# Aligned ring slots, earlier exponentials and two one-off weight buffers in a hybrid Mamba-2, latent-attention and mixture-of-experts layer

## The chip, the cores and the metric

The kernel runs on one core of a Trainium2 chip. The metric is the device time in microseconds of one execution; a measurement gives the median of several runs. Lower is better.

## What is computed

One layer of a trunk, for 256 tokens of width 1024, all in float32. A front part (RMSNorm, one input projection, a Mamba-2 mixer, a latent attention, gates, an output projection) gives the residual stream `x`. Behind it stands a mixture of 32 experts, of which each token uses four:

```python
def moe(h, w_router, b_router, w_gate_up, b_gate_up, w_down, b_down):
    logits = h @ w_router + b_router
    top_vals, top_idx = lax.top_k(logits, TOP_K)          # 4 of 32
    gates = jax.nn.softmax(top_vals, axis=-1)
    ...
    gu = xb @ w_gate_up[e] + b_gate_up[e]                 # 1024 x 2048
    glu = jnp.minimum(gu[..., :EXPERT_FF], SWIGLU_LIMIT)
    lin = jnp.clip(gu[..., EXPERT_FF:], -SWIGLU_LIMIT, SWIGLU_LIMIT)
    act = glu * jax.nn.sigmoid(SWIGLU_ALPHA * glu) * (lin + 1.0)
    return act @ w_down[e] + b_down[e]                    # 1024 x 1024
```

The weights of one expert are 12 MB, those of all 32 are 384 MB, and every expert's weights are read once.

## The kernel before

**Weights.** Every large weight comes from HBM in loads of at most 1024 KB (128 partitions x 8 KB, `SLOT` = 2048 floats a partition). The front part has 39 of them (`FRONT_SLOTS`), which go round through the six slots of the tile `raw`. The experts have 384 loads, 12 each: eight of `w_gate_up`, four of `w_down`. They go round through a ring of `RING` = 16 slots: the six of `raw` and ten more of `raw_more`, which lies where the front's `arena` lay. `place(n)` gives the slot of load n, `ring_slot(n)` its address; each slot has a semaphore, `raw_in`. `raw` is the first tile that is allocated, `raw_more` comes behind some forty small ones; the program's allocator places `raw` at byte 16,512 of a partition (64 x 256 + 128) and `raw_more` at byte 89,376 (349 x 256 + 32).

**Order of an expert.** The experts are taken in groups of `GE` = 4. Load numbers n count within a group: the first `HALF` = 4 are the first half of the group's first expert's `w_gate_up`, then `EJ` = 12 an expert: j = 0 to 3 the second half of `w_gate_up`, 4 and 5 half of `w_down`, 6 to 9 the first half of the next expert's `w_gate_up`, 10 and 11 the rest of `w_down`.

**The SP queue** (`block.sync`) issues all weight loads, in an order written out by hand. Near the end of the front it issues loads 0 to 9 (into `raw_more`, once the attention no longer needs the arena), the last two front loads, and then loads 10 to 15 into the slots of `raw`, each when the front's products have read what lay there. Then it waits for `routed`, reads a register and enters its loop, in which `rest_of_group` and `start_of_group` wait for `w_free` ahead of each load: load n of group G needs a count of 48 G + n + 1. `w_free` starts at 16 and TensorE adds one for each slot that it has used, so that load n waits until slot n - 16 is done.

**Routing and the first expert.** VectorE takes the top four (`choose`), finds each token's place in its experts (`place_tokens`), writes the `pick` matrices and then the load count that becomes `routed`. It waits for the exponentials of ScalarE (`top_exp`), normalises the gates and writes them into `give[:, GE - 1]` (`give_ready`). ScalarE, after `normalised(1)`, copies the eight gathered blocks (`gathered(k, 0)`, L719), and then takes the exponentials (L775). TensorE gathers the tokens of the first group by matmuls (`gather(k)`, L1529) into two banks in turn, `px[0]` and `px[1]`, and runs the first four slots between them (`first_half_slot(0, -1, j)`, L1542). Ahead of the fourth slot it transposes `give[:, GE - 1]` into the bank `px[0]` (L1604), for which it needs `give_ready` 1 and the copy of the last gathered block (`x_out` 8). Then it waits for `g_out`, reads the register and enters the loop, whose `turn` begins with two more transposes (L1580) and goes on with slot 4.

The other engines' work in the loop: ScalarE brings the sums out of PSUM (L726) and takes the sigmoid (L730), VectorE adds the biases and clamps (L1161 on) and adds the scattered results to `resid` (L1143).

Of the kernel before, what the change touches and what calls it, by code (L numbers as in the profile page):

```python
# [23 lines left out]
P = 128  # L24
# [3 lines left out]
KD = D // P  # L28
# [33 lines left out]
GE = 4  # L62
# [4 lines left out]
SLOT = 2048  # L67
RAW = 6
RING = 16
EJ = 12  # L70


# [3 lines left out]
HALF = 4  # L76
# [10 lines left out]
NF = len(FRONT_SLOTS)  # L87
# [33 lines left out]
def build(nc, x, w_in, w_q_up, w_kv_up, w_ssd_out, w_mla_out, w_o, w_router, w_gate_up, w_down,  # L121
# [4 lines left out]
    with ExitStack() as ctx:  # L126
        def sb(name, shape, dt=F32, where=ctx):
            return where.enter_context(nc.sbuf_tensor(name, shape, dt))

        def sem(name):  # L130
            return ctx.enter_context(nc.semaphore(name))


        raw = sb("raw", [P, RAW, SLOT])
        resid = sb("resid", [P, TT, D])
        gffn = sb("gffn", [P, KD])
# [46 lines left out]
        def carve(n, start=None):  # L183
            a = at[0] if start is None else start
            if start is None:
                at[0] += n
            return arena[:, a:a + n], a
# [8 lines left out]
        btok, _ = carve(2 * P)  # L196
        assert at[0] >= (RING - RAW) * SLOT
        hT_, hT_at = carve(2048)
# [38 lines left out]
        front.close()  # L237


        raw_more = sb("raw_more", [P, RING - RAW, SLOT])  # L240
        x2n = sb("x2n", [P, TT, D])
        x_ = sb("x_", [P, TT * D])
        give = sb("give", [P, GE, TT, P])
# [27 lines left out]
        small_in = sem("small_in")  # L271
        late_in = sem("late_in")
        raw_in = [sem(f"raw_in{r}") for r in range(RING)]
        filled = sem("filled")
        emptied = {"act": sem("emptied_act"), "dve": sem("emptied_dve")}
        consts = sem("consts")
# [52 lines left out]
        w_free = sem("w_free")  # L329
# [21 lines left out]
        def product(eng, name):  # L351

            eng.wait_ge(filled, INDEX[name] + 1)
            return bank(name)
# [5 lines left out]
        def front_slot(n):  # L360
            _, _, kk, _, cols, _ = FRONT_SLOTS[n]
            return raw[:, n % RAW, 0:kk * cols].rearrange("p (k n) -> p k n", k=kk)
# [4 lines left out]
        def nth(i, j, last=False):  # L367
            return HALF + EJ * i + j - (HALF if last else 0) if i >= 0 else j - 6

        def place(n):  # L370

            return (n + RAW) % RING

        def ring_slot(n):

            r = place(n)
            return raw[:, r, :] if r < RAW else raw_more[:, r - RAW, :]

# [3 lines left out]
        @block.sync  # L382
        def _(sp_):
            for t in range(TT):
                sp_.dma_start(resid[:, t, :], x[P * t:P * t + P, :]).then_inc(x_in[t], 16)
            def front_load(n):

                name, k0, kk, c0, cols, _ = FRONT_SLOTS[n]
                if n >= RAW:
                    sp_.wait_ge(filled, INDEX[FRONT_SLOTS[n - RAW][5]] + 1)  # L390
                src = weights[name].rearrange("(k p) n -> p k n", p=P)[:, k0:k0 + kk, c0:c0 + cols]
                sp_.dma_start(front_slot(n), src).then_inc(raw_in[n % RAW], 16)

            def load_slot(e, n):

                i, j = (n - HALF) // EJ, (n - HALF) % EJ
                if n < HALF:
                    src = w_gate_up[e, n]
                elif i == GE - 1 and j in range(6, 10):
                    src = w_gate_up[next_of(e), j - 6]  # L400
                elif j < 4:
                    src = w_gate_up[e + i, HALF + j]
                elif 6 <= j < 10:
                    src = w_gate_up[e + i + 1, j - 6]
                else:
                    src = w_down[e + i, j - 4 if j < 6 else j - 8]
                sp_.dma_start(ring_slot(n), src).then_inc(raw_in[place(n)], 16)  # L407

            def next_of(e):

                return 0 if isinstance(e, int) and e == EXPERTS - GE else e + GE

            def rest_of_group(G, e, ns=range(RING, HALF + GE * EJ)):
                for n in ns:
                    sp_.wait_ge(w_free, G * (GE * EJ) + n + 1)
                    load_slot(e, n)

            def start_of_group(G, e):
                for n in range(HALF, RING):
                    sp_.wait_ge(w_free, G * (GE * EJ) + n + 1)  # L420
                    load_slot(e, n)


            for n in range(NF - 2):
                front_load(n)
            sp_.wait_ge(filled, INDEX["O5"] + 1)
            for n in range(RING - RAW):
                load_slot(0, n)
            for n in range(NF - 2, NF):
                front_load(n)  # L430
            for m in range(NF - RAW, NF):
                sp_.wait_ge(filled, INDEX[FRONT_SLOTS[m][5]] + 1)
                load_slot(0, RING - RAW + m % RAW)
            sp_.wait_ge(routed, 1)
            runs = sp_.value_load(loadi[0:1, 1:2], min_val=0, max_val=PASSES * EXPERTS)
            with sp_.Fori(0, PASSES) as b:
                with sp_.If(runs > b * EXPERTS):
                    with sp_.Fori(0, NG - 1) as g:
                        rest_of_group(b * NG + g, g * GE)
                        start_of_group(b * NG + g + 1, g * GE + GE)  # L440
                    G, e, skipped = b * NG + NG - 1, EXPERTS - GE, nth(GE - 1, 6)
                    rest_of_group(G, e, range(RING, skipped))
                    with sp_.If(runs > b * EXPERTS + EXPERTS):
                        rest_of_group(G, e, range(skipped, HALF + GE * EJ))
                        start_of_group(b * NG + NG, 0)
                    with sp_.Else():
                        for j in (10, 11):
                            n = nth(GE - 1, j, last=True)
                            sp_.wait_ge(w_free, G * (GE * EJ) + n + 1)
                            sp_.dma_start(ring_slot(n), w_down[EXPERTS - 1, j - 8]).then_inc(raw_in[place(n)], 16)  # L450
            for t in range(TT):
                sp_.wait_ge(y_added, runs * 4 + 4 + 2 * t + 2)
                sp_.dma_start(out[P * t:P * t + P, :], resid[:, t, :]).then_inc(stored, 16)
            sp_.wait_ge(stored, 16 * TT)
# [94 lines left out]
        def _(act):  # L549
# [35 lines left out]
            for n in range(4):  # L585
                t, part = n % 2, n // 2
                src = product(act, f"lat{n}")
# [24 lines left out]
            for n in range(6):  # L612
                src = product(act, f"xbc{n}").rearrange("p (c t) -> p c t", c=2)
# [35 lines left out]
            for n in range(8):  # L649
                t = n // 4  # L650
                src = product(act, f"acumb{n}")
# [10 lines left out]
            for n in range(6):  # L662
                src = product(act, f"qT{n}").rearrange("p (h t) -> p h t", h=4)
# [14 lines left out]
            for n in range(6):  # L678
                src = product(act, f"kT{n}").rearrange("p (h t) -> p h t", h=4)
# [32 lines left out]
            for n in range(4):  # L712
                t, h = n % 2, n // 2
                src = product(act, f"mT{n}").rearrange("p (k t) -> p k t", k=4)
                act.activation(mT[:, 4 * h:4 * h + 4, P * t:P * t + P], src, ACT.Copy).then_inc(emptied["act"], 1)
            def gathered(k, G):

                act.wait_ge(x_filled, G * KD + k + 1)
                act.activation(xT[:, k, :, :].rearrange("p i s -> p (i s)"), px[k % 2][:, 0:GE * CAP],  # L719
                               ACT.Copy, scale=gffn[:, k:k + 1]).then_inc(x_out, 1)  # L720
# [47 lines left out]
            root(1)  # L768
            normalised(1)

            for k in range(KD):
                gathered(k, 0)
            act.wait_ge(top_done, 2)
            for t in range(TT):
                act.activation(tg[:, t, 0:4], top[:, t, 0:4], ACT.Exp, bias=tg[:, t, 4:5],  # L775
                               accum_out=tg[:, t, 5:6]).then_inc(top_exp, 1)
            act.wait_ge(g_filled, 1)
            act.activation(giveT[:, GE - 1, :], psm[:, 0:TOKENS], ACT.Copy).then_inc(g_out, 1)
            act.wait_ge(routed, 1)
# [22 lines left out]
            with act.Fori(0, PASSES) as b:  # L802
                with act.If(runs > b * EXPERTS):
                    with act.Fori(0, NG) as g:
                        G = b * NG + g
# [10 lines left out]
        def _(dve):  # L816
# [175 lines left out]
            def score_max(n):  # L992

                j, _, hs = SCORES[n]
                src = product(dve, f"S{n}")[:, 0:hs * P * (j + 1)].rearrange("p (h k) -> p h k", h=hs)
                settle(dve.tensor_reduce(nmax[:, n, 0:hs], src, AX.X, ALU.max))
                dve.tensor_scalar(nmax[:, n, 0:hs], nmax[:, n, 0:hs], -SCALE, None, ALU.mult).then_inc(max_done, 1)
# [214 lines left out]
        def _(pe):  # L1212
# [42 lines left out]
            for s in range(3):  # L1255
                for half in range(2):
                    n = 2 * s + half
# [118 lines left out]
            for n in range(6):  # L1376
                t, part = n % 2, n // 2
                o = begin(f"qT{n}")
                for k in range(4):
                    src = qb[:, t, 4 * part + k, 0:NOPE] if part < 2 else qr[:, t, P * k:P * k + P]  # L1380
# [4 lines left out]
            for n in range(6):  # L1385
                t, part = n % 2, n // 2
                o = begin(f"kT{n}")
                for k in range(4):
                    src = kv[:, t, 4 * part + k, 0:NOPE] if part < 2 else kr[:, t, 2 * k:2 * k + 2, :].rearrange("p h n -> p (h n)")
# [142 lines left out]
            def slot_landed(G, n):  # L1532

                before = sum(1 for m in range(NF) if m % RAW == place(n))
                pe.wait_ge(raw_in[place(n)], G * (GE * EJ // RING * 16) + 16 * (before + n // RING + 1))

            def gate_up_chunk(i, n, k, hf):

# [111 lines left out]
            with pe.Fori(0, PASSES) as b:  # L1650
                with pe.If(runs > b * EXPERTS):
                    with pe.Fori(0, NG) as g:
                        G = b * NG + g
# [63 lines left out]
```

## Time and profile before

| | us |
|---|---|
| median of three runs | 1301.79 (1301.11 to 1302.73) |
| the profiled execution's own time | 1299.74 |
| span of the profile (first to last instruction) | 1298.0 |

| engine | busy us | share of the span |
|---|---|---|
| TensorE, matmuls | 1221.3 | 94% |
| TensorE, weight loads | 493.3 | 38% |
| VectorE | 370.2 | 29% |
| ScalarE | 229.4 | 18% |
| GpSimd | 53.0 | 4% |
| queue of SP, share of 16 DMA engines | | 84.0% |

The mean granted TensorE clock is 0.995. All times are microseconds from the span's start. Matmuls are pipelined and their ends modelled, so a TensorE that is busy all the time need not be at its peak. A DMA share of 1 says that the sixteen DMA engines were at work all the time.

### The profile page before, as it was taken

How to read it: one execution, taken by the hardware profiler on the slowest of the kernel's cores; microseconds unless marked ns; L12 is line 12 of the kernel's file. 1: busy time of each engine (PE TensorE's matmuls, PEld its weight loads, DVE VectorE, ACT ScalarE, POOL GpSimd, SP SyncE). 2: the span in 40 equal slices, each digit the busy share in tenths (PEclk: the TensorE clock that was granted, in tenths of full speed). 3: DMA queues.
4: the chain of work that ended last, by engine and by line, in shares of the span. 5: the costliest groups of instructions: out<-in, count | busy, mean ns of one | idle time of the engine just before them, and what ended most of it. 6: DMA issues, size and time to landing. Idle time of an engine off the chain costs nothing.

```text
span 1298.0 us, 14496 instructions
## 1 busy us (share of the span) xinstructions
PE 1221.3 (94%) x5145; PEld 493.3 (38%) x5145; DVE 370.2 (29%) x792; ACT 229.4 (18%) x472; POOL 53.0 (4%) x51
## 2 busy tenths in 40 slices
PE   7999989999989999999999999988999999999887
PEld 4854457554523343343233223322422332233222
DVE  1521754221232223322222221322222232223222
ACT  1213225211221121121112001110210121011011
POOL 1001750000000000000000000000000000000000
PEclk9999999999989999999999999999999999999999
DMA  8435330348379999999999999999999999999996
GB/s 280 167 133 186 106 129 10 121 172 346 130 273 421 421 419 421 421 421 422 421 422 420 421 421 422 420 422 420 422 420 422 421 421 421 422 422 421 420 421 288
DMA packets 78139, 444.86 MB, mean 343 GB/s; under 512 B 8800, under 2 KB 11232, under 8 KB 28960
## 3 DMA queue, kind: packets, MB, share of 16 engines
q1 hardware_dynamic: 75568, 443.64, 84.0%
q10 hardware_dynamic: 2544, 0.87, 0.3%
q8 instruction: 15, 0.25, 0.1%
q14 instruction: 12, 0.10, 0.0%
HBM read 443.44 MB, written 1.05 MB: 342 GB/s over the span
## 4 chain that ended last, share of the span: by engine, by line
PE 49%; DMA 24%; SPq 23%; issue 2%; DVE 2%; ACT 1%; DVEq 0%
SPq L407 22%; PE bank L1242 14%; PE bank L1542 12%; DMA raw<-in_w_down 10%; DMA raw_more<-in_w_gate_up 9%; PE bank L1564 6%; DMA raw<-in_w_gate_up 4%; PE bank L1265 3%; PE bank L1529 3%; PE bank L1470 2%; PE bank L1587 2%; PE bank L1573 1%; PE bank L1424 1%; PE bank L1354 1%; PE bank L1334 1%
## 5 line engine op out<-in xcount | busy, mean ns | idle before, releaser
L1542 PE MATMUL bank<-raw_more,x_ 128*64 128x512 f32 x1296 | 306.9, 604 | 16.9 <-DMA raw_more<-in_w_gate_up 16.8
L1242 PE MATMUL bank<-raw,arena 128*128 128x512 f32 (+2 forms) x452 | 187.7, 575 | 2.3 <-DVE arena L891 1.0
L1542 PE MATMUL bank<-raw,x_ 128*64 128x512 f32 x752 | 178.1, 603 | 8.2 <-DMA raw<-in_w_gate_up 8.2
L1542 PEld LDWEIGHTS bank<-raw_more,x_ 128*64 128x64 f32 x1296 | 83.0, 137 | 192.0 <-issue 132.9
L1564 PE MATMUL bank<-raw_more,mid 128*64 128x512 f32 x624 | 145.8, 599 | 8.6 <-DMA raw_more<-in_w_down 7.3
L1143 DVE TENSOR_TENSOR resid<-bank,resid 128x512 f32<-128x512 f32 x132 | 85.0, 686 | 208.3 <-PE bank L1587 208.3
L1242 PEld LDWEIGHTS bank<-raw,arena 128*128 128x128 f32 x452 | 85.3, 190 | 99.2 <-issue 89.0
L1564 PE MATMUL bank<-raw,mid 128*64 128x512 f32 x400 | 93.5, 600 | 12.1 <-DMA raw<-in_w_down 12.1
L1161 DVE TENSOR_TENSOR gu<-bank,bgu 128x512 f32<-128x512 f32 x64 | 44.3, 692 | 208.1 <-PE bank L1573 208.1
L730 ACT ACTIVATE sg<-gu 128x256 f32<-128x256 f32 x64 | 26.6, 415 | 393.9 <-DVE gu L1164 393.9
L1542 PEld LDWEIGHTS bank<-raw,x_ 128*64 128x64 f32 x752 | 46.9, 136 | 106.5 <-issue 80.3
L1134 DVE TENSOR_SCALAR give<-slot_no,posl,gatel 128x128 f32<-128x128 f32 x70 | 20.8, 343 | 231.2 <-PE bank L1580 231.2
L1564 PEld LDWEIGHTS bank<-raw_more,mid 128*64 128x64 f32 x624 | 41.1, 136 | 108.7 <-issue 85.2
L1587 PE MATMUL bank<-ysb,giveT 64*128 64x512 f32 x264 | 74.2, 640 | 1.0 <-ACT ysb L735 1.0
L726 ACT ACTIVATE mid<-bank 128x512 f32<-128x512 f32 x64 | 38.1, 596 | 202.7 <-PE bank L1542 163.8
L1529 PE MATMUL bank<-pick,x2n 128*128 128x256 f32 x256 | 63.8, 392 | 0.2 <-DVE pick L1079 0.2
L1529 PEld LDWEIGHTS bank<-pick,x2n 128*128 128x128 f32 x256 | 45.9, 189 | 30.7 <-issue 25.7
L1564 PEld LDWEIGHTS bank<-raw,mid 128*64 128x64 f32 x400 | 26.3, 136 | 76.8 <-issue 51.8
L719 ACT ACTIVATE x_<-bank,gffn 128x256 f32<-128x256 f32 x64 | 30.3, 473 | 94.1 <-PE bank L1529 94.1
L1573 PEld LDWEIGHTS bank<-ident,mid 128*128 128x128 f32 x256 | 27.4, 140 | 46.9 <-issue 45.4
L1265 PE MATMUL bank<-arena,raw 128*128 128x256 f32 x192 | 41.6, 379 | 0.0
L1573 PE MATMUL bank<-ident,mid 128*128 128x128 f32 x256 | 41.6, 285 | 0.0
(261 smaller groups left out, 707.4 us busy)
## 6 DMA issues: line engine op xcount, KB each, us to landing
raw_more<-in_w_gate_up SPq DMA_DIRECT2D x162, 1024.0 KB, 26.5
raw<-in_w_gate_up SPq DMA_DIRECT2D x94, 1024.0 KB, 26.8
raw_more<-in_w_down SPq DMA_DIRECT2D x78, 1024.0 KB, 26.5
raw<-in_w_down SPq DMA_DIRECT2D x50, 1024.0 KB, 26.8
raw<-in_w_in SPq DMA_DIRECT2D x18, 1024.0 KB, 5.7
raw<-in_w_ssd_out SPq DMA_DIRECT2D x4, 1024.0 KB, 6.2
raw<-in_w_mla_out SPq DMA_DIRECT2D x4, 1024.0 KB, 6.3
raw<-in_w_o SPq DMA_DIRECT2D x4, 1024.0 KB, 11.6
```

Of the source, the lines that this page charges most:

```text
L407: sp_.dma_start(ring_slot(n), src).then_inc(raw_in[place(n)], 16)
L719: act.activation(xT[:, k, :, :].rearrange("p i s -> p (i s)"), px[k % 2][:, 0:GE * CAP], ACT.Copy, scale=gffn[:, k:k + 1]).then_inc(x_out, 1)
L726: act.activation(gusb[:, hf, :], pgu[hf], ACT.Copy).then_inc(gu_out, 1)
L1143: dve.tensor_tensor(resid[:, t, cols], psc[s] if bank_ is None else bank_, resid[:, t, cols], ALU.add).then_inc(y_added, 1)
L1161: dve.tensor_tensor(gu[:, :, :, :].rearrange("p c a s -> p (c a) s"), pst.rearrange("p (c s) -> p c s", c=8), bias, ALU.add).then_inc(t_re ...
L1242: ins = pe.matmul(o[:, 0:width], src[:, k, P * t:P * t + P], front_slot(s)[:, kk, c0:c0 + width], start=(k == 0), stop=(k == total - 1))
L1265: ins = pe.matmul(o[:, TOKENS * c:TOKENS * c + TOKENS], front_slot(sl)[:, k % 4, cc:cc + P], hT[:, k, :], start=(k == 0), stop=(k == KD - 1))
L1529: ins = pe.matmul(o, x2n[:, t, P * k:P * k + P], pick[:, t, :], start=(t == 0), stop=(t == TT - 1))
L1542: ins = pe.matmul(pgu[hf][CAP * part:CAP * part + CAP, :], xT[:, k, i, :], w[:, a:a + 512], start=(k == 0), stop=(k == KD - 1))
L1564: ins = pe.matmul(psy[CAP * s:CAP * s + CAP, :], actT[:, k, :], w[:, a:a + 512], start=(k == 0), stop=(k == KD - 1))
L1573: ins = pe.transpose(pst[:, P * c:P * c + P], gusb[:, hf, P * c:P * c + P], ident[:, :])
L1587: ins = pe.matmul(to[s], giveT[rows, of, P * t:P * t + P], ysb[rows, :], start=True, stop=True)
```

## The change

Three things. The first: a helper `pad` puts a filler tile ahead of `raw` and of `raw_more` where the next free byte isn't a multiple of 256. The second: ScalarE's two exponentials stand ahead of the eight copies of the gathered blocks. The third: the first expert's third and fourth slot (loads 2 and 3 of the very first group) go to a tile `head` of their own with two semaphores, and the ring counts without them (`use(n)`). So 18 loads stand ahead of the loop: 0, 1 and 4 to 17 in the ring, 2 and 3 in `head`, the latter issued ahead of load 15. Loads 18 and 19 are issued when slots 0 and 1 are done, ahead of the wait for `routed`; from load 20 on, the loads and what they wait for are those of before.

```diff
+HEAD = 2
...
+        def pad(name):
+
+            here = -(-nc.sbuf_base // 32) * 32
+            if here % 256:
+                sb(name, [P, (256 - here % 256) // 4])
+
+        pad("pad_raw")
         raw = sb("raw", [P, RAW, SLOT])
...
+        pad("pad_more")
         raw_more = sb("raw_more", [P, RING - RAW, SLOT])
+        head = sb("head", [P, HEAD, SLOT])
...
+        head_in = [sem(f"head_in{n}") for n in range(HEAD)]
...
+        def in_head(n):
+
+            return HALF - HEAD <= n < HALF
+
+        def use(n):
+
+            return n if n < HALF else n - HEAD
+
         def place(n):
 
-            return (n + RAW) % RING
+            return (use(n) + RAW) % RING
 
         def ring_slot(n):
 
+            if in_head(n):
+                return head[:, n - (HALF - HEAD), :]
...
-                sp_.dma_start(ring_slot(n), src).then_inc(raw_in[place(n)], 16)
+                sp_.dma_start(ring_slot(n), src).then_inc(head_in[n - (HALF - HEAD)] if in_head(n) else raw_in[place(n)], 16)
...
-            def rest_of_group(G, e, ns=range(RING, HALF + GE * EJ)):
+            def rest_of_group(G, e, ns=range(HALF + RING, HALF + GE * EJ)):
                 for n in ns:
                     sp_.wait_ge(w_free, G * (GE * EJ) + n + 1)
                     load_slot(e, n)
 
             def start_of_group(G, e):
-                for n in range(HALF, RING):
+                for n in range(HALF, HALF + RING):
...
-            for n in range(RING - RAW):
+            firsts = [n for n in range(HEAD + RING) if not in_head(n)]
+            for n in firsts[:RING - RAW]:
                 load_slot(0, n)
             for n in range(NF - 2, NF):
                 front_load(n)
             for m in range(NF - RAW, NF):
                 sp_.wait_ge(filled, INDEX[FRONT_SLOTS[m][5]] + 1)
-                load_slot(0, RING - RAW + m % RAW)
+                if m == NF - RAW:
+                    for n in range(HALF - HEAD, HALF):
+                        load_slot(0, n)
+                load_slot(0, firsts[RING - RAW + m % RAW])
+            for n in range(HALF - HEAD):
+                sp_.wait_ge(w_free, RING + n + 1)
+                load_slot(0, HEAD + RING + n)
             sp_.wait_ge(routed, 1)
...
-            for k in range(KD):
-                gathered(k, 0)
             act.wait_ge(top_done, 2)
             for t in range(TT):
                 act.activation(tg[:, t, 0:4], top[:, t, 0:4], ACT.Exp, bias=tg[:, t, 4:5],
                                accum_out=tg[:, t, 5:6]).then_inc(top_exp, 1)
+            for k in range(KD):
+                gathered(k, 0)
...
-                pe.wait_ge(raw_in[place(n)], G * (GE * EJ // RING * 16) + 16 * (before + n // RING + 1))
+                if in_head(n):
+                    pe.wait_ge(head_in[n - (HALF - HEAD)], 16)
+                else:
+                    pe.wait_ge(raw_in[place(n)], G * (GE * EJ // RING * 16) + 16 * (before + use(n) // RING + 1))
```

## Rows read from the trace of the kernel before

**Rows 1.** The page, part 2: GB/s of the DMA engines in 40 equal slices.

```profile
GB/s 280 167 133 186 106 129 10 121 172 346 130 273 421 421 419 421 421 421 422 421 422 420 421 421 422 420 422 420 422 420 422 421 421 421 422 422 421 420 421 288
```

**Rows 2.** Windows: length, each engine busy (count), granted clock, DMA share, GB/s.

```profile
409.40:434.30 24.90, 24.90 (x118) 7.97 (x116) 7.21 (x16) 2.90 (x6) 0.00 (x0) 1.00 1.01 420
434.30:449.20 14.90, 14.90 (x72) 4.80 (x70) 3.37 (x8) 1.32 (x3) 0.00 (x0) 1.00 1.01 420
...
1206.50:1231.40 24.90, 22.86 (x100) 6.49 (x98) 7.25 (x16) 2.30 (x5) 0.00 (x0) 1.00 1.01 420
1231.40:1246.30 14.90, 12.52 (x56) 3.53 (x54) 2.02 (x6) 1.89 (x4) 0.00 (x0) 1.00 1.01 422
409.40:1246.30 836.90, 796.33 (x3514) 265.52 (x3510) 216.05 (x489) 125.63 (x243) 0.00 (x0) 1.00 1.01 421
```

**Rows 3.** The page, part 6: DMA issues, count, KB each, us to landing.

```profile
raw_more<-in_w_gate_up SPq DMA_DIRECT2D x162, 1024.0 KB, 26.5
```

**Rows 4.** Windows, the end of the weight loads.

```profile
1283.00:1286.00 3.00, 3.00 (x16) 0.87 (x12) 1.61 (x5) 0.63 (x2) 0.00 (x0) 1.00 0.70 292
```

**Rows 5.** Timeline of the SP queue: start, length, line, operation, merged count.

```profile
310.96 23.66 SPq L407 DMA_DIRECT2D raw<-in_w_down  x2
...
356.04 17.94 SPq L407 DMA_DIRECT2D raw_more<-in_w_gate_up  x4
376.22 2.05 SPq L407 DMA_DIRECT2D raw_more<-in_w_down  x2
```

**Rows 6.** Windows of 2 us, behind the gathers.

```profile
370.00:372.00 2.00, 2.00 (x6) 0.54 (x6) 1.90 (x10) 1.14 (x2) 0.00 (x0) 0.50 0.00 0
...
374.00:376.00 2.00, 2.00 (x11) 0.84 (x12) 1.54 (x6) 1.98 (x4) 0.00 (x0) 0.94 0.61 164
```

**Rows 7.** Timeline of all engines, 357 to 375: start, length, idle before and releaser.

```profile
357.68 1.94 PE L1542 MATMUL bank<-raw_more,x_ 128*64 128x512 f32 x8
...
363.34 1.13 PE L1529 MATMUL bank<-pick,x2n 128*128 128x256 f32 x4
364.51 0.47 ACT L719 ACTIVATE x_<-bank,gffn 128x256 f32<-128x256 f32 x1 [2.46 <-PE bank L1529]
365.00 1.28 ACT L775 ACT_TABLE_LOAD   x1
...
367.00 0.17 DVE L1105 RECIPROCAL tg<-tg 128x2 f32<-128x2 f32 x1 [14.86 <-ACT tg L775]
...
368.87 0.23 DVE L1111 COPY give<-gates 128x128 f32<-128x128 f32 x1
...
369.15 0.69 PE L1604 MATMUL bank<-ident,give 128*128 128x128 f32 x2 [4.68 <-DVE give L1111]
...
369.77 3.68 PE L1542 MATMUL bank<-raw_more,x_ 128*64 128x512 f32 x8
...
371.54 0.24 PEld L1542 LDWEIGHTS bank<-raw_more,x_ 128*64 128x64 f32 x2 [0.62 <-issue]
...
373.39 0.69 PE L1580 MATMUL bank<-ident,give 128*128 128x128 f32 x2
...
374.01 3.75 PE L1542 MATMUL bank<-raw_more,x_ 128*64 128x512 f32 x16
...
374.43 0.17 DVE L1121 COPY posl<-pos 128x8 f32 x1 [1.64 <-issue]
```

**Rows 8.** The same timeline, 347 to 353.

```profile
347.54 1.15 ACT L757 ACTIVATE x2n<-resid,stat 128x1024 f32<-128x1024 f32 x1 [0.65 <-DVE stat L1051]
...
348.68 0.15 DVE L1063 TENSOR_SCALAR tg<-top 128x1 f32<-128x1 f32 x1
...
351.97 0.17 DVE L1103 CAST loadi<-load 128x2 int32<-128x2 f32 x1
...
352.27 0.47 ACT L719 ACTIVATE x_<-bank,gffn 128x256 f32<-128x256 f32 x1 [3.58 <-PE bank L1529]
```

**Rows 9.** Windows, loads 0 to 2 of the first expert.

```profile
288.90:296.30 7.40, 7.40 (x19) 3.31 (x18) 1.39 (x2) 0.00 (x0) 0.00 (x0) 1.00 1.01 427
```

More of the change, by code:

```diff
@@ L441, in _ @@
                     G, e, skipped = b * NG + NG - 1, EXPERTS - GE, nth(GE - 1, 6)
-                    rest_of_group(G, e, range(RING, skipped))
+                    rest_of_group(G, e, range(HALF + RING, skipped))
                     with sp_.If(runs > b * EXPERTS + EXPERTS):
```

## The prediction

> **What bounds the kernel now.** I read the page's slices first: from the thirteenth slice (about 390 us) on, the DMA engines move 419 to 422 GB/s in every slice but the last [rows 1]. Next the windows of that stretch: 421 GB/s over 837 us, DMA share 1.01 [rows 2]. One load of a ring slot is 1024 KB, and 1,048,576 B at 421 GB/s are 2.491 us. The DMA issues then say how deep the queue is: a load lands 26.5 us after its issue [rows 3], so some ten loads stand in it, and the engines never wait for an order. The 384 slot loads of the experts are the bound, not TensorE's 94% of busy time. The stream ends at about 1285.1: the window 1283 to 1286 still moves 292 GB/s times 3 us, 0.88 MB, which is 2.1 us at 421 GB/s [rows 4]. What follows the last load (the last down products, the scatter, the store) the change doesn't touch. So the end is: where the unbroken stream begins, plus loads left times the time of one, plus that tail.
>
> **Where does the unbroken stream begin?** Number the loads by n. The first 16 fill the ring; load 16+k waits until TensorE is done with slot k. The SP queue issues loads 16 to 19 between 356.0 and 374.0, in step with the gathers, and load 20 at 376.22 [rows 5]. From 370 to 372 the DMA engines move nothing, and of 374 to 376 they work 0.61 [rows 6]: 164 GB/s times 2 us are 0.33 MB, 0.8 us at 421, so load 19, issued at 373.98, moves from about 375.2 and is through at 377.7. Load 20 follows at once. From there 364 loads are left: 364 x 2.491 = 906.7 us, which gives 1284.4 against the 1285.1 above. The sum closes to 0.7 us.
>
> Why is TensorE late there? It finishes the last gather at 364.47 and next wants the gates of `give`. These hang on the exponentials, which ScalarE starts only after its eight copies: table load at 365.00, VectorE's reciprocal at 367.00, `give` done at 369.10, the transposes of L1604 at 369.15 after 4.68 us of idle time [rows 7]. That idle time also lowered the granted clock to 0.50, the lower of the two levels [rows 6], and the eight matmuls of one slot that take 1.94 us otherwise take 3.68 [rows 7].
>
> **The change, part by part.** *Exponentials ahead.* They need `top_done` 2, which VectorE gives at 348.83; ScalarE is free at 348.69 and has its first gathered copy at 352.27 [rows 8]. They take 365.00 to 367.00, 2.0 us, table load included [rows 7]: 348.8 to 350.8. That gap of 3.58 us covers them with 1.4 us to spare; without the cover they would delay the gathers one for one. Copies need no new table right behind an exponential: the copy of L778 follows it today in the same way. VectorE is busy with the load count until 352.14 [rows 8], then runs the 2.1 us from reciprocal to `give`: done at about 354.3, ten us before TensorE asks.
>
> What is late next is the copy of the last gathered block, 364.51 to 364.98 [rows 7], on which the same transposes wait because they write the same bank. They then start at 365.05. From transposes to slot took 0.62 at half the clock, so 0.31; the slot 1.94: done at 367.3. The idle time falls from 4.68 to 0.6 us, and I take the full clock as kept. Then come the loop entry and the transposes of L1580, again 0.31 for 0.62: the slot after them starts at 367.6, where it started at 374.01 [rows 7]. The loop entry (value load, branches) shows no row of its own. VectorE needs 1.64 us of issue time for it; between TensorE's last weight load in the slot ahead (371.78) and the next (about 373.4) lie 1.6 [rows 7]. If all of it stands in the open, the slot starts at about 368.5. Gain of TensorE 5.5 to 6.4 us; I take 6.0, as part of it lies under the slot's own matmuls.
>
> *The two one-off buffers.* Two loads more, the third and fourth slot, are issued at about 311, ahead of load 15 [rows 5]. Nothing in the front waits for what stands behind them: the loads of `w_o` are issued before. They take 5.0 us of DMA time, and that time is idle: the tenth slice (292 to 324.5 us) moves 346 of 421 GB/s, so 5.8 of its 32.4 us are free, and the eleventh 130, so 22 are [rows 1]. Loads 18 and 19 now go out when slots 0 and 1 are done (356 and 360), ahead of SP's wait for `routed`, behind which only load 20 stands, ten us later. But load 20 goes where slot 4 lay, and still waits for five slots: the buffers never come back into the ring. What they save is that load 19 need not be moved in front of it. Load 20 was issued at 376.22 and moved from 377.7; now it is issued at 376.22 - 6.0 = 370.2 and moves after the 1.2 us that load 19 showed from issue to movement, at 371.4. The start of the stream comes 6.3 us earlier, 0.3 of it by the buffers. Bounds for the buffers: 0, and 5.0 if both loads were taken off the stream; the five-slot wait speaks for the low end. Bounds for the start as a whole: 5.5 and 6.7.
>
> *Slots at multiples of 256 bytes.* From the declared sizes `raw` starts 128 bytes past such a multiple and `raw_more` 32 past. All 364 loads of the stream are touched. The trace doesn't show an aligned slot, but it shows the two offsets in turn: ten loads go to `raw_more` (24.9 us), six to `raw` (14.9 us), 39.9 us in all, and they keep this beat. In six pairs of windows `raw_more` has 420, 420, 420, 421, 421, 420 (mean 420.3) and `raw` 420, 422, 422, 422, 421, 422 (mean 421.5) (first and last pair in [rows 2]). If an aligned slot takes what `raw` takes, ten sixteenths of 907 us get 0.28% faster: 1.6 us. One bound is 0 (the two differ for another reason). The other end is the fastest stretch of slot loads, 427 GB/s from 288.9 to 296.3 [rows 9]: 907 x (1 - 421/427) = 12.7 us. That stretch fills `raw_more`, at the worse offset, and reaches 427 all the same, so its speed comes from the short queue, not from alignment; I take the nearer row, 1.6. For below nothing I find no row.
>
> The Trainium skill (DMA: Bandwidth & Descriptors, "How a descriptor splits into AXI transactions") says that a descriptor which doesn't start on a 256-byte multiple also pays for the bytes between that multiple and its start. By that, `raw` (128 bytes in front of each 8192) would be the slower one. The rows have it the other way, 421.5 against 420.3.
>
> *Sum:* 6.3 + 1.6 = 7.9 us off the profiled run's 1299.74, 1291.8. The median of the runs before is 1301.79, 2.05 above that run; the forecast is made against the median: **1293.9 us**. By its own bounds (5.5 to 6.7, and 0 to some 4): 1291 to 1296.5.
>
> **Rivals.** (a) *Bytes in front cost time.* Each packet pays for its distance from the multiple: (10 x 32 + 6 x 128) / 16 = 68 bytes per 8192, 0.8% of 907 us, 7.5 us. With the 6.3: 1288.0. For it: nothing in the stream but such loads, and 421 leaves room. Against it: the order of `raw` and `raw_more` in [rows 2]. This is the skill's rule above, taken at its word.
> (b) *Aligned slots run at 427 throughout.* 12.7 + 6.3 = 19.0: 1282.8. For it: that rate exists [rows 9]. Against it: it exists at an offset of 32.
> (c) *A new wait at the loop's door.* The exponentials go, and the loop entry, ScalarE's copy of `giveT` and its table load stand there instead; TensorE idles once more and stays at half the clock through the slots behind. Half the clock costs 1.74 us a slot (3.68 - 1.94), two slots 3.5: the start gains 2.8 and the sum is 4.4, 1297.4. Against it: a gap of 0.6 us where 4.68 was.
> (d) *Slower: aligned slots take longer.* If all 16 slots begin on the same kind of boundary, and if it is the unequal starts that keep the sixteen DMA engines from falling into step, the stream loses. It decides from a loss that eats 6.3 us: 6.3 / 364 = 17 ns a load, 421 down to 418. At 415 it costs 13.1 us and the kernel ends at 1308.6. For it: the offset nearest to a multiple, 32, is the slower of the two. Against it: the two differ by only 0.3%.
> (e) *The change doesn't align.* If the padding leaves the slots off the multiple, the 6.3 alone stay: 1295.5, inside the forecast's own range.
>
> **How the numbers follow.** Forecast, with (e), 0.62; (a) 0.10; (b) 0.08; (c) 0.08; (d) 0.06; 0.06 for something unseen in the loop or the front, spread around no change. The likeliest is 1293.9. The range takes in (a), (b) and (c): 1281.5 to 1298, leaving out (d) and most of the unseen. A measurement of this kernel can tell about 0.2% (2.6 us) from no change. All of the forecast, (a), (b) and (c) lie beyond it, which is 0.88 faster; 0.06 the same; 0.06 slower.
>
> **What would show it.** The transposes of L1604 at about 365.1 after some 0.6 us of idle time; granted clock 1.00 in all windows from 364 to 376; the exponentials of L775 (now above the gathers) at 349 to 351; load 20 issued near 370.2; the first slot of the loop at 367.6 to 368.5. For the rate: the long window at 421 or 422 GB/s; 424 and more speaks for (a), 427 for (b), 418 and less for (d). The span should be near 1290. I am wrong if the stream shows gaps after 372, as load 20 then isn't its start; if the clock is still 0.50 there; or if the rate moves by more than 2 GB/s.

## The result, and the profile after

| | before | after |
|---|---|---|
| median us | 1302.15 | 1283.57 |
| the profiled execution's own time | 1299.74 | 1283.59 |
| span of its profile | 1298.0 | 1281.9 |

The changed kernel takes 0.9857 of the time of the one before (95% interval 0.984 to 0.9875): 18.6 us less, where 7.9 were forecast. The sign and the range held; the size is more than double.

The page's GB/s slices of the changed kernel, which answer to [rows 1], and its DMA issues, which answer to [rows 3]:

```profile
GB/s 269 148 166 168 131 132 1 67 139 424 195 205 427 425 427 427 428 427 427 428 427 428 427 428 427 428 427 428 427 428 427 428 427 428 426 428 427 428 426 299
...
raw_more<-in_w_gate_up SPq DMA_DIRECT2D x162, 1024.0 KB, 26.0
```

From the thirteenth slice on, 425 to 428 GB/s stand where 419 to 422 stood, with the queue as deep as before (26.0 us from issue to landing). The windows of the stream, the same quantities as in [rows 2]:

```profile
409.40:1226.40 817.00, 787.37 (x3482) 264.84 (x3478) 214.46 (x485) 125.21 (x242) 0.00 (x0) 1.00 1.01 427
...
568.90:593.80 24.90, 24.90 (x115) 8.67 (x115) 8.12 (x20) 6.19 (x10) 0.00 (x0) 1.00 1.01 428
593.80:608.70 14.90, 14.90 (x70) 4.75 (x68) 4.81 (x10) 1.01 (x2) 0.00 (x0) 1.00 1.01 426
```

The difference between the two tiles is gone, and so is the whole of it: all of the ring runs at 427. Counting the trace's 8 KB packets, 128 to a load, gives the sharper figure: from the middle packet of load 24 to that of load 383 it took 894.4 us before and 881.2 after, 13.3 us less (from the unrounded times). Nearly every packet of the stream now lasts 309 ns; before, 309 was the duration of about one in seven, and the most frequent ones in loads to `raw_more` were 313 and 320.

The start of the stream, in the SP queue's timeline (as [rows 5]) and in the windows (as [rows 6]):

```profile
359.64 4.12 SPq L428 DMA_DIRECT2D raw_more<-in_w_gate_up  x2
373.83 2.41 SPq L428 DMA_DIRECT2D raw_more<-in_w_down  x2
```

```profile
370.00:372.00 2.00, 1.89 (x10) 0.54 (x8) 0.38 (x3) 1.40 (x2) 0.00 (x0) 1.00 0.00 0
372.00:374.00 2.00, 2.00 (x12) 0.71 (x10) 1.21 (x4) 1.98 (x4) 0.00 (x0) 1.00 0.03 8
374.00:376.00 2.00, 2.00 (x14) 0.74 (x10) 0.00 (x0) 0.55 (x1) 0.00 (x0) 1.00 0.44 102
```

Load 20 is issued at 373.83, 2.4 us earlier than before and not the 6.0 of the forecast, and it moves from about 375. Why only 2.4 the timeline of all engines tells (as [rows 7] and [rows 8]):

```profile
352.50 1.28 ACT L801 ACT_TABLE_LOAD   x1
...
354.09 0.28 ACT L801 ACTIVATE tg<-top,tg 128x4 f32<-128x4 f32 x1
...
356.04 0.47 ACT L747 ACTIVATE x_<-bank,gffn 128x256 f32<-128x256 f32 x1 [1.58 <-PE bank L1557]
...
367.11 1.13 PE L1557 MATMUL bank<-pick,x2n 128*128 128x256 f32 x4
368.28 0.47 ACT L747 ACTIVATE x_<-bank,gffn 128x256 f32<-128x256 f32 x1 [2.46 <-PE bank L1557]
...
368.90 0.41 PE L1635 MATMUL bank<-ident,give 128*128 128x128 f32 x2 [0.66 <-ACT x_ L747]
...
369.24 1.94 PE L1573 MATMUL bank<-head,x_ 128*64 128x512 f32 x8
```

```profile
371.29 0.43 PE L1611 MATMUL bank<-ident,give 128*128 128x128 f32 x2
...
371.65 3.65 PE L1573 MATMUL bank<-raw_more,x_ 128*64 128x512 f32 x16
```

Everything from the last gather on is as forecast. The exponentials lie in the gap ahead of the first copy, 352.5 to 354.5. The transposes wait 0.66 us for the last copy, at the full clock. Slot 4 starts 4.54 us after the start of the last gather (367.11 to 371.65) where it took 10.67 (363.34 to 374.01): 6.1 us less. But that gather itself starts 3.8 us later. The front part lost them, 3.4 of them at two places of the chain of work, shown for the kernel before and then for the changed one:

```profile
12.88 19.63 PE bank L1242 x64
...
231.21 6.92 PE bank L1242 x16
```

```profile
12.86 21.94 PE bank L1270 x64
...
233.88 8.05 PE bank L1270 x16
```

The same matmuls took 2.3 us more at the start and 1.1 more at 234. At the second place the window 234 to 238 has a granted clock of 0.75 in the changed kernel and of 1.00 in the one before. In the trace's record of the clock the first entry at full clock stands 17.6 us into the span, against 12.4. No line of the change is in either place. One and the same program shows this too. The changed kernel without its two buffers was profiled twice (under "The experiments", once with each group of runs), with the first full clock at 17.4 and at 11.4 us. The last gather of the two:

```profile
367.03 1.13 PE L1536 MATMUL bank<-pick,x2n 128*128 128x256 f32 x4
...
364.56 1.13 PE L1536 MATMUL bank<-pick,x2n 128*128 128x256 f32 x4
```

That is 2.5 us without any change of the program. And nineteen runs of the kernel before on one chip lie between 1300.4 and 1306.9 us.

The sum of the two profiles: load 24 is moved 2.2 us earlier (389.5 to 387.3), and the stream from there takes 13.3 less, 15.5 of the 16.1 between the spans. The remaining 2.5 of the measured 18.6 lie in the profiled run before, 2.4 us under its median.

### The profile page after: what moved, and what is told of

Same layout as the page of the kernel before. It is cut to its first block, busy times and chain, and to the rows that moved or that the text cites. A ratio compares the mean times of both kernels' runs of the same rounds, so it can differ in the third digit from the quotient of the medians.

```text
span 1281.9 us, 14493 instructions
## 1 busy us (share of the span) xinstructions
PE 1220.5 (95%) x5145; PEld 496.2 (39%) x5145; DVE 369.8 (29%) x792; ACT 229.4 (18%) x472; POOL 53.0 (4%) x51
## 4 chain that ended last, share of the span: by engine, by line
PE 46%; SPq 42%; DMA 7%; issue 3%; DVE 2%; ACT 0%; DVEq 0%
SPq L428 42%; PE bank L1270 15%; PE bank L1573 11%; PE bank L1595 5%; DMA raw_more<-in_w_gate_up 4%; PE bank L1293 3%; PE bank L1498 2%; DMA raw<-in_w_gate_up 2%; PE bank L1557 2%; PE bank L1618 2%; PE bank L1604 1%; PE bank L1452 1%; PE bank L1382 1%; PE bank L1362 1%; DVE arena L961 0%
## 5 line engine op out<-in xcount | busy, mean ns | idle before, releaser
L1270 PE MATMUL bank<-raw,arena 128*128 128x512 f32 (+2 forms) x452 | 191.2, 584 | 2.3 <-DVE arena L919 1.0
L1573 PE MATMUL bank<-raw,x_ 128*64 128x512 f32 x736 | 171.0, 600 | 9.4 <-DMA raw<-in_w_gate_up 8.0
L1595 PE MATMUL bank<-raw_more,mid 128*64 128x512 f32 x624 | 145.4, 599 | 11.7 <-DMA raw_more<-in_w_down 11.3
## 6 DMA issues: line engine op xcount, KB each, us to landing
raw<-in_w_o SPq DMA_DIRECT2D x4, 1024.0 KB, 11.4
```

The costliest lines, as they stand in the source:

```text
L1270: ins = pe.matmul(o[:, 0:width], src[:, k, P * t:P * t + P], front_slot(s)[:, kk, c0:c0 + width], start=(k == 0), stop=(k == total - 1))
L1573: ins = pe.matmul(pgu[hf][CAP * part:CAP * part + CAP, :], xT[:, k, i, :], w[:, a:a + 512], start=(k == 0), stop=(k == KD - 1))
L1595: ins = pe.matmul(psy[CAP * s:CAP * s + CAP, :], actT[:, k, :], w[:, a:a + 512], start=(k == 0), stop=(k == KD - 1))
```

## The experiments

**One part alone.** Three kernels with one part of the change each, and one with two.

```diff
+        pad("pad_raw", 0)                 # next multiple of 256 bytes
         raw = sb("raw", [P, RAW, SLOT])
...
+        pad("pad_more", 0)
         raw_more = sb("raw_more", [P, RING - RAW, SLOT])
```

> The kernel before with nothing but the two fillers: raw and raw_more start at multiples of 256 bytes. Theory A (the start of a slot within 256 bytes sets the rate of the stream): the long window runs at 427 GB/s, a load takes 2.454 us instead of 2.491, and 364 loads make the kernel 13.4 us faster, 1288.8 against 1302.2. Theory B (the rate rose because of something else in the change, the two buffers or the earlier start): 421 GB/s and 1302. The predicted value of the recorded working, 1.6 us, would give 1300.6.

Measured: 1288.1 us against 1303.17, ratio 0.989 (0.9872 to 0.9909). The long window:

```profile
409.40:1226.40 817.00, 787.87 (x3486) 264.74 (x3484) 215.47 (x486) 125.02 (x241) 0.00 (x0) 1.00 1.01 427
```

Theory B falls: two fillers of SBUF, and nothing else, bring the whole rate. By the interval they are worth 11.9 to 16.7 us. With the fillers `raw` starts at byte 16,640 (65 x 256) and `raw_more` at 89,600 (350 x 256), an odd and an even multiple of 256, and both run at 427: a start at a multiple of 512 isn't needed.

```diff
-            for k in range(KD):
-                gathered(k, 0)
             act.wait_ge(top_done, 2)
...
+            for k in range(KD):
+                gathered(k, 0)
```

> The kernel before with the exponentials ahead of the eight gathered copies, nothing else. My working: TensorE reaches slot 4 about 6 us earlier, measured from the end of the last gather (9.5 us there before), clock 1.00 from 364 to 376, rate 421 GB/s; 6.0 us faster, 1296.2. Rival (the wait moves to the loop's door): under 3 us, 1299 or more.

Measured: 1297.41 us, 5.8 us under the median of the kernel before; ratio 0.9964 (0.9952 to 0.9977), which is 4.7 us (3.0 to 6.3); 421 GB/s in the long window. From the start of the last gather to slot 4:

```profile
368.25 1.13 PE L1529 MATMUL bank<-pick,x2n 128*128 128x256 f32 x4
...
370.04 0.41 PE L1604 MATMUL bank<-ident,give 128*128 128x128 f32 x2 [0.66 <-ACT x_ L719]
...
370.38 1.94 PE L1542 MATMUL bank<-raw_more,x_ 128*64 128x512 f32 x8
...
372.42 0.43 PE L1580 MATMUL bank<-ident,give 128*128 128x128 f32 x2
...
372.79 3.65 PE L1542 MATMUL bank<-raw_more,x_ 128*64 128x512 f32 x16
```

It takes 4.54 us, 6.1 less than [rows 7]. The rival of a new wait at the loop's door falls by this trace (its "under 3 us" lies at the very end of the interval): the transposes of L1580 start 0.1 us after the end of the slot ahead of them (370.38 + 1.94, then 372.42). Here too the last gather comes late (368.25 against 363.34), in a kernel without fillers and buffers, so the late front isn't the fillers' or the buffers' doing.

```diff
+        head = sb("head", [P, HEAD, SLOT])
...
         def place(n):
-            return (n + RAW) % RING
+            return (use(n) + RAW) % RING
```

> The kernel before with the two one-off buffers alone (slots not aligned, exponentials where they were). My working: load 20 still waits for five slots, so the buffers give 0.3 us or, with the late fourth slot of this version, up to 1.5: load 20 is issued at about 376 as before and moves 1.2 us later instead of at 377.7. 1301.9. Rival (each of the two loads is taken off the stream, 2 x 2.49 us): 1297.2.

Measured: 1300.84 us against 1303.17, ratio 0.9996 (0.9979 to 1.0012). No gain, and 4.9 us are outside the interval.

> The changed kernel without the two buffers: fillers and earlier exponentials on the kernel before. If the buffers give 0.3 us this takes 1283.9, the same as the changed kernel within its spread; if they take two loads off the stream, 1288.5.

Measured: 1282.36 us, ratio 0.9849 (0.9822 to 0.9876), no slower than the changed kernel. The fronts of the two profiles happen to be equal (last gather at 367.03 here and at 367.11 with the buffers), and so is the start of the stream: load 24 is moved at 387.3 in both. The parts add up: 0.989 x 0.9964 = 0.9854.

**What of the alignment counts?** The same fillers with other remainders, all without the other two parts.

```diff
-        pad("pad_raw", 0)
+        pad("pad_raw", 128)
...
-        pad("pad_more", 0)
+        pad("pad_more", 128)
```

> The kernel before with both tiles 128 bytes past a multiple of 256 (raw as before, raw_more moved from 32 to 128). Theory A1 (any start off a multiple of 256 costs the same): 421 GB/s, 1302. Theory A2 (what counts is a smaller unit, and the 421.5 of raw in the kernel before was dragged down by the loads to raw_more between which it stood): 427 GB/s, 1288. Theory A3 (my recorded reading: each tile has the rate that its rows showed): 421.5 to 422 GB/s in both, 1300.6.

Measured: 1300.15 us, ratio 0.9985 (0.9973 to 0.9998); a load takes 2.487 us on average:

```profile
409.40:1226.40 817.00, 779.16 (x3440) 260.74 (x3438) 211.98 (x478) 124.02 (x239) 0.00 (x0) 1.00 1.01 422
```

> Both tiles 64 bytes past a multiple of 256. A1: 421 GB/s. A2 with a unit of 64 bytes: 427 GB/s; with a unit of 128: 421 or less. A3 says nothing here.

Measured: 1299.64 us, ratio 0.9986 (0.9969 to 1.0004); 422 GB/s, again 2.487 us a load. With 64 and 128 alike, a smaller unit (A2) falls. Nearly all of the loss stays at either, which is A1 with a small extra for the distance of 32: in the median of the loads 2.494 us there, 2.485 at both 64 and 128, 2.453 on the multiple. The run with both tiles at 128 also fits A3, by which each tile has the rate that its rows showed.

The two mixed kernels change one remainder each:

> raw stays 128 bytes past a multiple, raw_more (ten of sixteen slots) is put on one. If each load has the rate of its own tile, the windows of raw_more show 427 GB/s and those of raw 421 to 422, and the mean is 425 (a gain of 8 to 9 us, 1294). If a misplaced load spoils its neighbours in the queue, both stay near 421 to 423. If 128 is as good as 0, 427 in both, 1288.

Measured: 1293.62 us, ratio 0.9925 (0.9892 to 0.9957). The windows of loads 42 to 44 and 106 to 108, all to `raw`, and the long one:

```profile
439.90:447.40 7.50, 7.50 (x36) 2.46 (x36) 2.69 (x5) 0.00 (x0) 0.00 (x0) 1.00 1.01 425
...
597.30:604.70 7.40, 7.40 (x36) 2.34 (x33) 2.40 (x7) 2.45 (x4) 0.00 (x0) 1.00 1.02 430
...
409.40:1226.40 817.00, 788.36 (x3488) 265.19 (x3488) 217.35 (x490) 124.86 (x241) 0.00 (x0) 1.00 1.01 427
```

Six slots of sixteen are misplaced by 128, and the stream runs at 427 all the same. The third expectation had this rate, but for a reason that the run with all slots at 128 (422) refutes; nor was its time met. In the profiles this run is 5.0 us longer than the one with the fillers alone, though its stream takes only 0.8 more. Of the rest, 3.3 us lie ahead of load 24 (396.9 against 393.6): the front ran at the lower clock for longer (granted clock 0.50 from 196 to 200, where it was 1.00 in the other). What set the clock back there stays open.

> The mirror: raw on a multiple, raw_more stays 32 bytes past one. Each load with its own tile's rate: raw 427, raw_more 420, mean 422.6, 3.5 us faster, 1298.7. Neighbours spoiled: 420 to 421 in both, 1302.

Measured: 1295.42 us, ratio 0.995 (0.9927 to 0.9973). The windows of the two tiles look like "each load with its own tile's rate", but the mean is 424 and not 422.6. Loads 35 to 40 (to `raw_more`) and 43 to 47 (to `raw`), and the long window:

```profile
416.50:431.40 14.90, 14.90 (x72) 5.01 (x70) 3.82 (x11) 2.30 (x5) 0.00 (x0) 1.00 1.01 421
436.50:448.80 12.30, 12.30 (x60) 3.99 (x56) 3.33 (x7) 1.01 (x2) 0.00 (x0) 1.00 1.01 427
...
409.40:1226.40 817.00, 783.47 (x3460) 262.75 (x3456) 214.31 (x484) 123.73 (x239) 0.00 (x0) 1.00 1.01 424
```

Worked out from the packets: the time from one load's start (the mean over its packets) to the next one's, the median for each place in the ring (loads 64 and up; ten places of `raw_more`, then six of `raw`), in us:

```
place           0     1     2     3     4     5     6     7     8     9 |  10    11    12    13    14    15
before        2.493 2.494 2.494 2.494 2.494 2.494 2.494 2.494 2.494 2.488| 2.484 2.485 2.484 2.485 2.485 2.487
raw 0, more 32 2.453 2.453 2.463 2.489 2.494 2.494 2.494 2.494 2.494 2.481| 2.456 2.453 2.453 2.453 2.453 2.453
raw 128, more 0 2.454 2.453 2.453 2.453 2.453 2.453 2.453 2.453 2.453 2.453| 2.453 2.453 2.453 2.453 2.468 2.473
```

This is a pattern in time, not by place. After a row of well placed loads the first two misplaced ones (offset 32) or the first four (offset 128) still take 2.453 us; only then does the time rise, over two or three loads at an offset of 32. One well placed load brings it back. A misplaced load costs nothing by itself; a row of them does. With that the fast stretch of [rows 9] has its explanation: the windows show 427 for the first loads of the burst and then 420, in the same tile at the same offset:

```profile
296.30:303.60 7.30, 7.30 (x19) 3.23 (x18) 1.39 (x2) 0.00 (x0) 0.00 (x0) 1.00 1.01 420
```

To test that, half the slots were misplaced, but never two in a row:

```diff
+        pad("pad_raw", 0)
-        raw = sb("raw", [P, RAW, SLOT])
+        raw = sb("raw", [P, RAW, SLOT + 32])
...
+        pad("pad_more", 0)
-        raw_more = sb("raw_more", [P, RING - RAW, SLOT])
+        raw_more = sb("raw_more", [P, RING - RAW, SLOT + 32])
```

> The kernel before with both tiles aligned but a slot pitch of 8320 bytes instead of 8192, so that the slots start in turn on a multiple of 256 and 128 past it: as many misplaced loads as well placed ones. Per-load theory (each load has the rate of its own start): half at 2.453 and half at 2.486 us, 424.5 GB/s. Backlog theory (from the two mixed runs: a misplaced load is slow only as the fourth or later of an unbroken row of them, and one well placed load clears it): 427 GB/s, the same as all aligned, 1288.

Measured: 1290.32 us, ratio 0.9898 (0.9864 to 0.9932), and 881.5 us from load 24 to load 383, where all aligned took 881.2:

```profile
409.40:1226.40 817.00, 787.25 (x3482) 264.49 (x3482) 215.22 (x485) 124.94 (x241) 0.00 (x0) 1.00 1.01 427
```

The per-load theory (424.5) falls and the backlog theory holds, for an offset of 128; slots in turn at 0 and 32 weren't run. What it is that piles up, and where, no run here shows: "backlog" is a name for the pattern.

**Why are the buffers worth nothing?** Three kernels side by side.

> The changed kernel, beside the same without its two buffers. 1283.6 if it holds.

Measured: 1281.56 us, ratio 0.9834 (0.9811 to 0.9858).

> The changed kernel without its two buffers. My working gives them 0.3 us, so the two take the same time within 1 us. Rival: each buffer takes a load off the stream, 4.9 us more here, 1288.5.

Measured: 1280.8 us, ratio 0.983 (0.9806 to 0.9855). Without the buffers the kernel is no slower; the rival's 4.9 us aren't there.

```diff
+        AGAIN = range(HALF + RING, HALF + RING + HEAD)          # loads 20 and 21
+        def last_reader(n):
+            return n - 14 if n < 18 else n - 30 if n < 20 else n - 48 if n < 22 else n - 18 if n < 38 else n - 16
...
-                    sp_.wait_ge(w_free, G * (GE * EJ) + n + 1)
+                    sp_.wait_ge(w_free, G * (GE * EJ) + last_reader(n) + RING + 1)
...
+            for n in AGAIN:
+                sp_.wait_ge(w_free, RING + n - 18 + 1)
+                load_slot(0, n)
```

> The changed kernel, but loads 20 and 21 of each group go to the two buffers too, as soon as the slots 2 and 3 have been used (367 and 371 us in the profile of the changed kernel, where load 20 waits until slot 4 is done at 374), and the other 46 loads of a group go round in the 16 ring slots. If load 20's wait for the fifth slot is what makes the buffers worthless, the stream is unbroken from load 21 at about 372.5, where load 21 moves at 377.5 in the changed kernel: 5.0 us faster, 1278.6. If the buffers are worthless for another reason: 1283.6.

Measured: 1281.2 us, ratio 0.9823 (0.9798 to 0.9848), the same as its two neighbours within their spread. The windows at the start of the stream and 100 us later:

```profile
366.00:370.00 4.00, 3.34 (x16) 1.36 (x14) 0.60 (x2) 0.86 (x2) 0.00 (x0) 1.00 0.77 289
370.00:374.00 4.00, 3.90 (x20) 1.26 (x18) 1.59 (x6) 3.88 (x5) 0.00 (x0) 1.00 0.73 258
...
464.00:468.00 4.00, 4.00 (x20) 1.09 (x18) 0.65 (x2) 0.00 (x0) 0.00 (x0) 1.00 0.75 242
468.00:472.00 4.00, 4.00 (x22) 1.46 (x20) 2.63 (x7) 0.42 (x1) 0.00 (x0) 1.00 1.08 377
472.00:476.00 4.00, 4.00 (x20) 1.29 (x18) 1.39 (x5) 1.28 (x1) 0.00 (x0) 1.00 0.91 332
```

The same windows of the changed kernel, run beside it:

```profile
366.00:370.00 4.00, 3.34 (x16) 1.36 (x14) 0.60 (x2) 0.86 (x2) 0.00 (x0) 1.00 0.39 164
370.00:374.00 4.00, 3.89 (x20) 1.26 (x18) 1.59 (x6) 3.40 (x5) 0.00 (x0) 1.00 0.02 4
...
464.00:468.00 4.00, 4.00 (x20) 1.03 (x16) 0.74 (x2) 0.00 (x0) 0.00 (x0) 1.00 1.02 430
468.00:472.00 4.00, 4.00 (x22) 1.51 (x22) 2.57 (x6) 0.29 (x1) 0.00 (x0) 1.00 1.01 426
472.00:476.00 4.00, 4.00 (x20) 1.29 (x18) 1.83 (x6) 1.41 (x2) 0.00 (x0) 1.00 1.01 426
```

The mechanism is confirmed in its first half: with a second use of the buffers the DMA engines work from 370 to 374, where they stood still, and load 24 is moved 5.5 us earlier (382.1 against 387.6; 0.5 of it is the front's). From there to load 383 the kernel then takes 884.5 us instead of 881.2 and gives 3.3 of them back. It loses them between 464 and 476, when the second group's loads 9 to 13 wait: in this version they wait for the slot 14 loads ahead instead of 16, behind the gathers that TensorE does between the slots of the first group's last expert (448 to 462), when it frees slots slowly. What is left, 2.2 us, is too little for these runs to tell. With the same two buffers, the order of use alone moves the start of the stream by 5 us; more buffers weren't tried, an order that avoids the second wait wasn't either, and no version here is measurably faster than the changed kernel.

## Why the prediction was right in its direction and wrong in size

**What bounds the kernel** held. The 364 loads after the start were the bound; the change of the stream's rate and start accounts for 15.5 of the 16.1 us between the profiles.

**The exponentials** held: 6.0 us forecast at slot 4, 6.1 seen in the changed kernel and in the one that moves nothing else, and 4.7 (3.0 to 6.3) in the time of the latter. They lay in the gap that was named, and no clock was lost. The start of the stream came 2.2 us earlier instead of 6.3 because the front lost 3.8 us at places that the change doesn't touch, and because the buffers' 0.3 didn't show. That the front can come out some microseconds later stands in no term of the prediction.

**The buffers** held within what can be told: 0.3 forecast, none seen. The reason that was given, load 20's wait for the fifth slot, is borne out by the trace of the version that lets loads 20 and 21 go first, not by its time.

**The alignment failed**: 1.6 us forecast, 13.3 seen, 11.7 too little. The start of the stream errs the other way, 4.1 us less gained than forecast. The rest of the 10.7 us between forecast and result (7.9 against 18.6) is no term of the sum: 2.5 us by which the medians lie farther apart than the two profiles, and 0.6 that the start and the rate leave over. The failing step is "if an aligned slot takes what `raw` takes". `raw` lay 128 past a multiple and was itself misplaced. 128 and 32 differ by 0.3%, but both are 1.3% and more off the aligned 2.453 us. The row was near in appearance and of the wrong kind: it compared two misplaced tiles. The second misreading stands beside it. The 427 GB/s of [rows 9] was put down to a short queue, and so taken as a bound only; and in the bounds of the sum this 12.7 us became "0 to some 4", a figure for which no row is given. In the changed kernel the queue is as deep as ever and the rate is 427; the stretch was fast because a row of misplaced loads had only begun. Rival (b), aligned slots at 427 throughout, had the right rate and about the right price (12.7 us, 13.3 seen), and 8% of the chance. That its total of 1282.8 lies so near the measured 1283.57 is partly luck: it counts 6.3 us for the start, of which 2.2 came, and the profiled run's distance from its median makes up for part of that. Two of the prediction's own signs of being wrong came: the rate moved by 6 GB/s, and the DMA engines still stood nearly still from 372 to 374 (8 GB/s); the second is the late front's doing.

**Rival (a)**, time for the bytes in front of each packet, falls: it wants offset 128 to cost four times offset 32, and 128 costs less (2.485 against 2.494 us). The Trainium skill (DMA: Bandwidth & Descriptors, "How a descriptor splits into AXI transactions") tells the rule of reads: a transaction that doesn't start on a multiple of 256 bytes fetches from the multiple below, and the bytes that nobody uses cost time too. In these runs the place that was moved is where a load is written. They agree with it in the unit of 256 bytes (64 and 128 bytes past the multiple are as slow as each other, the multiple is fast), and not in how the cost grows, nor in that a single misplaced load costs nothing here.

**Rivals (c), (d) and (e)** fall: no idle time at the loop's door, no slower stream, and the fillers do align, as the change of rate shows.

## What to carry to other kernels

Where a kernel lives on one stream of weight loads, put the landing slots at multiples of 256 bytes in SBUF; a few hundred bytes of filler bought 1.1% here, more than the other two parts together. A row from a neighbouring case is only a stand-in if it differs from the target in the same kind: two misplaced tiles say nothing about a well placed one, and the fastest stretch in the trace deserves an explanation before it is set aside. And more buffers ahead of a stream start it earlier only if the load behind them no longer waits, and only keep the gain if no later wait gives it back.

## What the runs showed of the hardware

- With one core at work, a sustained stream of 1 MB loads (128 x 8 KB) runs at 427 GB/s (2.453 us a load, packets of 309 ns) into slots on a multiple of 256 bytes, at 422 at offsets of 64 and 128, and at 420 in rows of ten loads at an offset of 32.
- The loss needs a row: it sets in at the third misplaced load in a row at an offset of 32 and at the fifth at an offset of 128, and one well placed load ends it. Slots in turn on the multiple and 128 bytes past it run at the full 427.
- TensorE's granted clock isn't the same from run to run: in two profiles of one program the first full clock came at 11.4 and at 17.4 us, and its last gather at 364.56 and at 367.03. Between the profiles of the kernel before and the changed one it was 3.8 us, with one more fall of the clock, at about 233 us.
